# Moving the adaLN shift sums of a decoder trunk's prologue from the vector engine to the matrix engine, and re-placing units around its output stage

## The diff under test

The shift sums leave VectorE: `mod_rows` multiplies each shift unit on TensorE into the same rows of the bank that hold the scale sums. For that the condition lies in a table CZ with zeros between its copies, so that even rows of a block of 32 get the scale sum and odd rows the shift sum; `columns` then reads both with one product of two columns (C_LEAD has two columns now). The bias pieces move into group 0 and the start of group 1. The load order puts the three weight units of a group after its third, fourth and fourth scale unit. Parts of `opening_unit` (two k-tiles at a time) are laid between the modulation sums. In the latent-attention stage `rotate` comes one step earlier, before `cmp_add(0)`; in the output stage the loads and sums of adaLN units are distributed anew (10 in the first part and 4 later, where 9 and 5 were), and `values(11)` is issued within a product unit.

```diff
-C_BLK, C_LEAD, C_STACK, C_GROUP = 605, 609, 610, 642
-C_ALL = 646
+C_BLK, C_LEAD, C_STACK, C_GROUP = 605, 609, 611, 643
+C_ALL = 647
...
-    c[:, C_LEAD] = i % 32 == 0
+    c[:, C_LEAD:C_LEAD + 2] = i[:, None] % 32 == np.arange(2)[None, :]
...
+        self.CZ = G[:, 1280:1280 + 34 * KT].rearrange("p (k z) -> p k z", z=34)
...
         for g in range(4):
-            scale_unit(g, 0)
-            if g:
-                weight_unit(2, g - 1)
-            scale_unit(g, 1)
-            scale_unit(g, 2)
+            for i in range(3):
+                scale_unit(g, i)
             weight_unit(0, g)
+            scale_unit(g, 3)
             weight_unit(1, g)
-            scale_unit(g, 3)
-        weight_unit(2, 3)
+            weight_unit(2, g)
...
-        for n, count in enumerate((0, 1, 1, 1, 2, 1, 1, 2)):
+        for n, count in enumerate((1, 1, 1, 2, 1, 2, 1, 1)):
...
-        self.even_out = [plan.chunk("out0", i, rows(t["even_out"][i], 512), (0, 0, 5, 0)[i], early=early[i] if i < 2 else ()) for i in range(4)]
+        self.even_out = [plan.chunk("out0", i, rows(t["even_out"][i], 512), (0, 0, 4, 0)[i], early=early[i] if i < 2 else ()) for i in range(4)]
...
-        last_use = [("bias_kept", 5), ("y_added", ("out0", 3)), ("y_added", ("down02", 3)), ("y_added", ("out1", 3))]
+        last_use = [("columns", 3), ("y_added", ("out0", 3)), ("y_added", ("down02", 3)), ("y_added", ("out1", 3))]
...
-            wait("row_used", ("row", g))
+            wait("shift_used", 4 * g + 3)
...
             hi(c0.w[g])
-            hi(c1.w[g])
...
+        def opening_unit(c, j, ks=range(4)):
...
-            for k in range(4):
+            for k in ks:
...
+            if 3 in ks:
+                ins.then_inc(m["w_used"].sem, 1)
...
         def bias_piece(q):
             wait("oh_ready", q)
-            if q % 2:
+            if q == 4:
+                wait("columns_read", 0)
+            elif q:
                 wait("bias_kept", q - 1)
-            else:
-                wait("columns_read", q // 2)
...
-        def scale_rows(g, i):
-
-            u = m.scales[4 * g + i]
+        def cond_rows(k, src, odd, start, stop):
+
+            return mm(m.PS[32 * (k % 4):32 * (k % 4) + 32, 6, :], m.CZ[:, k, odd:odd + 32], src, start=start, stop=stop)
+
+        def mod_rows(g, i):
+
+            u, n = m.scales[4 * g + i], 4 * g + i
             pe.wait_ge(m.raw_full[u.s % RING], 16 * (u.s // RING + 1))
             if g and i == 0:
                 wait("row_kept", g - 1)
             for k in range(4):
-                kt = u.kt + k
-                ins = mm(m.PS[32 * k:32 * k + 32, 6, :], m.COND[:, kt:kt + 1].to_broadcast([P, 32]), m.RAW[:, u.s % RING, 512 * k:512 * k + 512],
-                         start=i == 0, stop=i == 3)
+                ins = cond_rows(u.kt + k, m.RAW[:, u.s % RING, 512 * k:512 * k + 512], 0, i == 0, False)
             m["row_used"].tick(ins, ("ada", u.n))
-            if i == 3:
-                m["row_used"].noted["row", g] = m["row_used"].value
+            pe.wait_ge(m.pro_full[n % RING], 16 * (n // RING + 1))
+            for k in range(4):
+                ins = cond_rows(4 * i + k, m.PRO[:, n % RING, 512 * k:512 * k + 512], 1, False, i == 3)
+            m["shift_used"].tick(ins, n)
 
         def columns(g):
 
             wait("row_kept", g)
-            if g:
-                wait("bias_kept", 2 * g - 1)
+            if g < 2:
+                wait("bias_kept", (3, 5)[g])
+            both = m.PS[:, 7, 0:2 * KT].rearrange("p (s k) -> p s k", k=KT)
             for j in range(4):
-                mm(m.PS[:, 7, 4 * g + j:4 * g + j + 1], m.ROWS[:, P * j:P * j + P], m.CON[:, C_LEAD:C_LEAD + 1], start=True, stop=True)
-            wait("shift_step", ("sum", g))
-            for j in range(4):
-                at = 512 * g + P * j
-                ins = mm(m.PS[:, 7, KT + 4 * g + j:KT + 4 * g + j + 1], m.ACC[:, at:at + P], m.ONE[:, 0:1], start=True, stop=True)
+                ins = mm(both[:, :, 4 * g + j], m.ROWS[:, P * j:P * j + P], m.CON[:, C_LEAD:C_LEAD + 2], start=True, stop=True)
             m["columns"].tick(ins, g)
 
         c0, c1, c2 = m.even_in[:3]
-        wait("silu_done", "cond")
-        for g in range(4):
-            scale_rows(g, 0)
-            if g:
-                opening_unit(c0, g - 1)
-                bias_piece(2 * g - 2)
-            scale_rows(g, 1)
-            if g:
-                opening_unit(c1, g - 1)
-            else:
-                x_raw(0)
-                x_raw(1)
-                spread_both()
-            scale_rows(g, 2)
-            if g:
-                bias_piece(2 * g - 1)
-                opening_unit(c2, g - 1)
-            scale_rows(g, 3)
-            if g == 0:
-                x_raw(2)
-                x_raw(3)
+        bias_piece(0)
+        wait("cond_spaced", 0)
+        mod_rows(0, 0)
+        bias_piece(1)
+        x_raw(0)
+        x_raw(1)
+        mod_rows(0, 1)
+        spread_both()
+        bias_piece(2)
+        mod_rows(0, 2)
+        x_raw(2)
+        bias_piece(3)
+        x_raw(3)
+        mod_rows(0, 3)
+        columns(0)
+        for g in range(1, 4):
+            opening_unit(c0, g - 1)
+            mod_rows(g, 0)
+            if g == 1:
+                bias_piece(4)
+            opening_unit(c1, g - 1, (0, 1))
+            mod_rows(g, 1)
+            if g == 1:
+                bias_piece(5)
+            opening_unit(c1, g - 1, (2, 3))
+            mod_rows(g, 2)
+            opening_unit(c2, g - 1, (0, 1))
+            mod_rows(g, 3)
             columns(g)
+            opening_unit(c2, g - 1, (2, 3))
         for c in (c0, c1, c2):
...
-        def out_unit(i, j, half):
+        def out_unit(i, j, half, within=lambda: None):
...
+                if k % 2 == 0:
+                    within()
...
-        out_unit(1, 2, 1)
-        values(11)
+        out_unit(1, 2, 1, lambda: values(11))
...
-        def shift(g, i):
-
-            n = 4 * g + i
-            dve.wait_ge(m.pro_full[n % RING], 16 * (n // RING + 1))
-            acc = m.ACC[:, 512 * g:512 * g + 512]
-            for k in range(4):
-                kt = 4 * i + k
-                src, by = m.PRO[:, n % RING, 512 * k:512 * k + 512], m.COND[:, kt:kt + 1]
-                if kt == 0:
-                    ins = TS(acc, src, by, None, ALU.mult)
-                else:
-                    dve.wait_ge(m["shift_step"].sem, m["shift_step"].value)
-                    ins = STT(out=acc, in0=src, scalar=by, in1=acc, op0=ALU.mult, op1=ALU.add)
-                m["shift_step"].tick(ins, (g, kt))
-            m["shift_step"].noted["used", n] = m["shift_step"].value
-            if i == 3:
-                m["shift_step"].noted["sum", g] = m["shift_step"].value
...
+        def spaced():
+
+            link(V.memset(m.CZ, 0.0))
+            wait("silu_done", "cond")
+            m["cond_spaced"].tick(V.tensor_copy(m.CZ[:, :, 0:34:2], m.COND[:].unsqueeze(2).to_broadcast([P, KT, 17])), 0)
...
         steps(0)
-        shift(0, 1)
+        spaced()
+        steps(1)
+        keep_bias(0)
+        steps(2)
         inverse_root(("norm", 0), 2, D)
         for tb in range(2):
             ins = TS(m.DG[:, tb, :], m.ID, m.RS[:, 3, tb:tb + 1], None, ALU.mult)
         m["diag_ready"].tick(ins, 0)
-        shift(0, 2)
+        keep_bias(1)
         wait("spread_done", 0)
         link(V.tensor_copy(m.RSP, m.PS[:, 5, 0:T]))
         rooted(0)
         rooted(1)
-        lo(m.even_in[0].w[0])
-        shift(0, 3)
+        keep_bias(2)
+        steps(3)
         rooted(2)
+        keep_bias(3)
         rooted(3)
-        lo(m.even_in[1].w[0])
+        c0, c1, c2 = m.even_in[:3]
+        lo(c0.w[0])
         opened(0)
-        steps(1)
-        c0, c1, c2 = m.even_in[:3]
+        lo(c1.w[0])
         for g in range(1, 4):
-            shift(g, 0)
+            if g == 1:
+                steps(4)
+                steps(5)
+                keep_bias(4)
             lo(c2.w[g - 1])
-            shift(g, 1)
-            keep_bias(2 * g - 2)
-            if g < 3:
-                steps(2 * g)
-            shift(g, 2)
+            if g == 1:
+                keep_bias(5)
             lo(c0.w[g])
-            keep_bias(2 * g - 1)
-            if g < 3:
-                steps(2 * g + 1)
-            shift(g, 3)
+            opened(g)
             lo(c1.w[g])
-            opened(g)
         lo(c2.w[3])
...
+        rotate()
         cmp_add(0)
-        rotate()
         lo(mla[6])
+        ada(mla_ada[5][0])
         cmp_add(1)
-        for u in mla_ada[5]:
-            ada(u)
+        ada(mla_ada[5][1])
...
+        out_ada = m.out_ada
         lo(c0[0])
         eo_low(0)
+        ada(out_ada[0][0])
         logits(8)
         eo_low(1)
         lo(c1[0])
         eo_low(2)
-        ada(m.out_ada[1][0])
+        ada(out_ada[1][0])
         outputs(8)
```

(38 more changed lines are left out.)

## What the kernel has to compute

```python
cond = jax.nn.silu(c)
mod = (cond @ ada_w[i] + ada_b[i])[:, None, :]
sh1, sc1, g1, sh2, sc2, g2 = jnp.split(mod, 6, axis=-1)
h = rmsnorm(x, norm_mix[i]) * (1.0 + sc1) + sh1
y = nsa_mla_mixer(h, ...)          # begins with h @ w_in, 2048 x 4248 in layer 0
x = x + g1 * y
```

## Baseline

| what | value |
|---|---|
| time, median of 3 | 2502.98 us |
| profiled execution: time, span | 2503.7 us, 2501.9 us |
| TensorE busy (matmul) | 2421.1 us, 97% of the span |
| VectorE busy | 1701.3 us, 68% |
| ScalarE busy | 1029.8 us, 41% |
| TensorE, first four slices of 62.5 us | 5, 8, 9, 9 tenths |
| granted clock, same slices | 8, 8, 9, 9 tenths |
| moved by the DMA, same slices | 372, 354, 278, 357 GB/s |
| chain that ended last | PE 84%, DVE 8%, DMA 3%, issue 3%, ACT 2% |

### Its profile

How to read it: one execution, slowest core, us unless ns; L and a number is a source line. 1 busy time by engine, 2 the same in 40 slices (tenths; PEclk the granted TensorE clock), 3 DMA queues, 4 the chain that set the end, 5 groups by cost and what they waited for, 6 DMA issues and landing times.

```text
span 2501.9 us, 29147 instructions
## 1 busy us (share of the span) xinstructions
PE 2421.1 (97%) x11664; PEld 1985.2 (79%) x11664; DVE 1701.3 (68%) x1352; ACT 1029.8 (41%) x981; POOL 13.4 (1%) x29
## 2 busy tenths in 40 slices
PE   5899799999999999999999999999999999999998
PEld 3678688778878887888888888888788888888886
DVE  6878977886776667666767666677766554445446
ACT  2234435443433333343545444545433333433334
POOL 0000000000000000000000000000000000000000
PEclk8899989999999999999999999999999999999999
DMA  9879866867886878778746555788678655555553
GB/s 372 354 278 357 314 255 237 309 234 253 313 321 236 304 253 314 257 271 310 252 162 240 214 207 208 277 310 303 230 266 309 222 194 184 187 193 191 186 193 125
DMA packets 89413, 637.68 MB, mean 255 GB/s; under 512 B 10192, under 2 KB 11088, under 8 KB 12640
## 3 DMA queue, kind: packets, MB, share of 16 engines
q1 hardware_dynamic: 87376, 627.35, 68.7%
q0 software_dynamic: 1360, 6.33, 0.7%
q10 hardware_dynamic: 576, 2.59, 0.3%
HBM read 634.10 MB, written 2.13 MB: 254 GB/s over the span
## 4 chain that ended last, share of the span: by engine, by line
PE 84%; DVE 8%; DMA 3%; issue 3%; ACT 2%; SPq 0%; DVEq 0%; ACTq 0%
PE PS L1175 25%; PE PS L1177 25%; PE PS L1176 25%; DVE WLO L1923 2%; DVE ACC L1936 1%; ACT WHI L693 1%; DMA PRO<-in_ada_open 1%; DVE ACC L2042 1%; PE PS L1253 1%; PE PS L1760 1%; DMA RAW<-in_ada_open 1%; PE PS L1344 1%; PE PS L1345 1%; PE PS L1346 0%; PE PS L1805 0%
## 5 line engine op out<-in xcount | busy, mean ns | idle before, releaser
L1175 PE MATMUL PS<-WHI,AHI 128*128 128x512 f32 x2024 | 794.9, 393 | 3.5 <-DVE WLO L1923 1.5
L1177 PE MATMUL PS<-WHI,ALO 128*128 128x512 f32 x2024 | 788.4, 390 | 0.0
L1176 PE MATMUL PS<-WLO,AHI 128*128 128x512 f32 x2024 | 787.6, 389 | 0.0
L1923 DVE TENSOR_TENSOR WLO<-RAW,WHI 128x2048 fp32r<-128x2048 f32 (+2 forms) x217 | 492.2, 2268 | 313.1 <-ACT WHI L693 313.0
L693 ACT ACTIVATE WHI<-RAW 128x2048 fp32r<-128x2048 f32 (+2 forms) x217 | 411.9, 1898 | 671.9 <-PE PS L1177 503.4
L2525 DVE TENSOR_TENSOR WLO<-RAW,WHI 128x2048 fp32r<-128x2048 f32 x174 | 398.8, 2292 | 351.0 <-ACT WHI L1016 351.0
L1016 ACT ACTIVATE WHI<-RAW 128x2048 fp32r<-128x2048 f32 x174 | 333.7, 1918 | 577.8 <-PE PS L1177 559.8
L1175 PEld LDWEIGHTS PS<-WHI,AHI 128*128 128x128 f32 x2024 | 380.1, 188 | 85.4 <-DVE WLO L2525 3.8
L1177 PEld LDWEIGHTS PS<-WHI,ALO 128*128 128x128 f32 x2024 | 379.9, 188 | 79.7
L1176 PEld LDWEIGHTS PS<-WLO,AHI 128*128 128x128 f32 x2024 | 380.3, 188 | 76.6
L1175 PE MATMUL PS<-WHI,GHI 128*128 128x512 f32 x864 | 340.6, 394 | 5.6 <-DVE WLO L1923 4.7
(11 more groups left out here) (341 smaller groups left out, 1720.3 us busy)
## 6 DMA issues: line engine op xcount, KB each, us to landing
RAW<-in_ffn SPq DMA_DIRECT2D x264, 1024.0 KB, 5.0
RAW<-in_ada_w SPq DMA_DIRECT2D x160, 1024.0 KB, 5.3
RAW<-in_fox_in SPq DMA_DIRECT2D x64, 1024.0 KB, 5.0
RAW<-in_even_in SPq DMA_DIRECT2D x28, 1024.0 KB, 7.2
RAW<-in_ada_open SPq DMA_DIRECT2D x16, 1024.0 KB, 8.9
PRO<-in_ada_open SPq DMA_DIRECT2D x16, 1024.0 KB, 11.1
RAW<-in_even_out SPq DMA_DIRECT2D x16, 1024.0 KB, 7.0
RAW<-in_fox_out SPq DMA_DIRECT2D x16, 1024.0 KB, 6.0
```

The source lines that it names most:

```text
L1175: mm(dst(tb), xh, whi[:, k, :], start=first and k == 0, stop=False)
L1176: mm(dst(tb), xh, wlo[:, k, :], start=False, stop=False)
L1177: ins = mm(dst(tb), xl, whi[:, k, :], start=False, stop=last and k == nk - 1)
L1923: TT(m.w_view(m.WLO, u), m.w_view(m.RAW, u), m.w_view(m.WHI, u).bitcast(F32), ALU.subtract).then_inc(m["lo_ready"].sem, 1)
```

## Timing with the edit

The edit saved 0.96% of the run time.

The changed kernel takes 2480.03 us (median of 4 runs, 2478.35 to 2481.34) against 2504.22 us for the kernel before, measured with it: 24.2 us less, ratio 0.9904, 95% interval 0.9893 to 0.9916. The prediction, 2491.5 us with a range of 2483 to 2500, had the direction and missed the range.

The account below looks back on a forecast made before the run. The prediction took the first 150 us as mixed-limited, loads waiting for VectorE to free shift-ring slots. An earlier last group (9 us), the clock (1 to 2 us) and re-placed units (1 us) led to 2491.5 us, range 2483 to 2500.

Parts of the forecast that it names:

- TensorE has idle time in the first 150 us: First 150 us: TensorE is not yet the limit, busy 42.2 of 50 us from 100 to 150 us.
- an earlier start of the last group shortens the whole kernel: Prologue: what brings the last group's start at 140.47 us forward shortens the kernel; 9 us gained.
- the loads waited for VectorE to free slots of the shift ring: First 150 us: loads wait for VectorE to free shift-ring slots; the last shift units land only at 133.5 us.
- the last sums' units land at 126 to 128 us: Prologue: 46.6 MB at 377 GB/s land by then with some loss; last group starts at about 131 us, not 140.5.
- The half unit in front of the last group: Prologue: sum, copy, columns and first tiles take about 4 us more, behind half a product unit, before the last group.
- TensorE's new products are hidden: Prologue: added products, priced like the scale sums at 22.3 us, hide behind the longer loads but for about 1 us.
- the clock is worth 1 to 2 us: Prologue: a denser TensorE keeps the full clock in place of 0.80 to 0.86, worth 1 to 2 us.
- the re-placed units are worth 1 us: Stage around 450 to 500 us: TensorE idles 4 us there; the re-placed units were given 1 us.
- The way to the other side: Each prologue group: 22 us of new products at half clock become the bottleneck, about 2510 us; chance of slower 0.05.

## Afterwards

### Why the prediction was partly right: the direction, not the sizes, and of the mechanism a part

The main cause of the 24.2 us (2504.2 to 2480.0) is the prologue: with it changed alone the kernel took 2488.6 us against 2503.5, 14.9 us less. Three things were changed in it, and they gain only together: the shift sums (4 MB of weights per group) moved from VectorE to TensorE, the loads got a new order, and the products behind the sums were cut in halves and laid between them. With the new load order alone the kernel took 2504.2 us against 2504.3. With the sums moved, but load order and whole products as before, it took 2495.6 us, and what it gained lay in the later stages. With the sums moved and the products halved, but the old load order, it took 2508.0 us; with everything but the halving, 2489.2 us. The other 7 to 9 us come from two later stages.

- That TensorE has idle time in the first 150 us, and that an earlier start of the last group shortens the whole kernel by as much: right. The start moved from 140.47 to 128.46 us, the clock gave 2 us more behind it, and these 14 us stood to the end, as the last unit of the kernel starts 25.3 us earlier including the two later gains.
- That the loads waited for VectorE to free slots of the shift ring: wrong. The trace of the kernel before puts down no wait of the load queue to that ring; in the first 150 us the queue waited 84 us for low halves, and 32 us for TensorE's scale sums. And with 48 us of arithmetic whose results nobody uses laid on VectorE again, the changed kernel took 2486.8 us: more than half of the prologue's 14.9 us stayed, and in its trace only the first group became slower. With three quarters of the shift sums left out of the kernel before, 9.1 us were gained; this work did cost time there. That it did so through the low halves behind it and through the sums for which `columns` waits (4.8 us of TensorE's idle time) is how I read the trace; the two were not tried apart.
- That the last sums' units land at 126 to 128 us at 377 GB/s, for a start of the last group at 131 us: mis-sized, by less than the total. I took the rate of the first 25 us as the DMA's best, but these hold the start-up (113 GB/s in the first 3.75 us of the changed kernel, 415 to 437 in the next five such parts). From 50 to 100 us it moved 407 and 417 GB/s; the last unit landed at 122.7 us, and the last group started at 128.46. So this term was 12.0 us where I had 9, and the prologue as a whole 14.1 us in the trace where I had 10 to 11. The half unit in front of the last group, which the forecast had, is there. The Trainium skill, "DMA: Bandwidth & Descriptors", section "Where 436 GB/s comes from", names 435 GB/s as the ceiling of the ports; the highest stretch of 25 us in these traces had 421, and parts of 3.75 us read up to 437.
- That TensorE's new products are hidden: right in the sum, and they were fewer microseconds than the 22 priced, 14.1 net, as the scale sums also fell from 22.3 to 18.8 us. But it hangs on the load order, as the 2508.0 us show. That the clock is worth 1 to 2 us: right, about 2 us, as the first ten products of the last group took 0.23 us each instead of 0.43.
- That the re-placed units are worth 1 us, for TensorE idles 4 us between 450 and 500 us: this is the step that failed most, and with it the range. It stood for 9.3 us (24.2 less the prologue's 14.9), and for 7.1 us when each stage was changed by itself. The latent-attention stage had no term at all; putting `rotate` ahead and parting two adaLN sums there was worth 4.3 us by itself (2499.2 against 2503.5 us). For the output stage I looked at one stretch, but the stage idles from 440 us on (TensorE busy 7.79 of 10 us from 440 to 450, 7.61 from 450 to 460), and the traces before and after draw 6 to 7 us apart there; alone it gave 2.8 us. So about a third of the gain came from another placing of instructions and loads within two stages. In both, the chain of the kernel before runs through VectorE work and then through landings (5.0 us of one load, 16.0 us of two); that slots held too long are the whole of it is not shown.
- The way to the other side that I named was that the new products become the bottleneck and the halved ones wait behind them for units in flight, for 2510 us. Its time came out with the old load order (2508.0 us), but by another path: there the load queue stands still, for up to 17.2 us, for a low half that waits for products behind the sums, and TensorE waits 16.9 us for the sums' units. The new load order is what keeps this away, and I did not see that it had this part.
- The first theory behind the result, that moving the sums does most of it, fell too: with load order and halving both undone the kernel took 2495.6 us, and in its trace the prologue was no faster than before (its end 1.2 us later), so that the 8.0 us it gained are those of the later stages.

Open: about 2 us of the 24.2 lie in none of the three parts by themselves, and the output stage's own share is known only as 1 to 6 us. Its trace lost 3.3 us between 205 and 253 us, where nothing was changed, as loads landed later. In the same stretch the trace with three quarters of the shift sums left out lost 3.4 us and the one with whole products 2.7 us. In the output stage the opposite happens: with only the latent-attention stage changed, a lead of 1.2 us became 4.5 us there and just behind. Why leads shrink in the one place and grow in the other is not shown.

### What to carry to other kernels

When one queue issues all loads into a ring, price a change by who frees each slot: write down, for each load, the slot that it takes and the instruction that frees it, and look for rate zero in the DMA's rows, not only for idle time of the busiest engine. Work moved to another engine needs the load order looked at again: here the new order alone was worth nothing, and the moved sums with the old order were worth nothing with whole products and cost time with halved ones. An engine's row of long operations in front of a slot's last reader can put a whole landing into the chain, even where that engine is busy only 68% of the whole span. And price every place that a diff touches: the one without a term gave 4.3 us.

### What the runs showed of the hardware

- Scale and shift sums with 32 stationary columns in f32: 16 records take 1.85 us at full clock, that is 8 products of 128x512 at 0.23 us each, as much as one of the three fp32r products of a split tile (0.23 us).
- Loads of 1 MB from HBM into two rings of four slots ran at 407 to 421 GB/s over the best stretches of 25 us, against 377 in the first 25 us.
- TensorE dropped to half clock in the prologue of before (0.59 from 25 to 50 us, where it was busy 16.4 of 25 us). In the changed kernel, busy 20.8 us in that stretch, 0.86 was granted. The Trainium skill, "TensorE: Matmul & The Clock Gate", section "What's actually happening", gives 1.2 GHz for an idle and 2.4 GHz for a busy engine. By an estimate from these two figures the 512 columns of one product take 0.43 and 0.21 us; the traces have 0.43 and 0.23.
